# Each expert's output stored by two transfers, one per half of the columns

## What was changed

The store of an expert's output is issued as two DMAs, one for each half of the columns: partitions 0 to 63 of the buffer go to columns 0 to 511 of the 64 rows in HBM, partitions 64 to 127 to columns 512 to 1023. Both add 16 to the semaphore on which the one transfer added 16, so that all counts on `st_y` and `st` go up by 32 for each store in place of 16. Bytes, rows, buffers, order and waits are otherwise the same.

```diff
     def store_count(layer, e):
 
-        return 16 * (layer * (NE // NYO) + e // NYO + 1)
+        return 32 * (layer * (NE // NYO) + e // NYO + 1)
...
             for k in range(NYO):
-                pool.wait_ge(st_y[k], 16 * (NE // NYO) * (layer + 1))
+                pool.wait_ge(st_y[k], 32 * (NE // NYO) * (layer + 1))
...
             def store(row0, table, y, done):
 
-                return act.dma_start(table[bass.ds(row0, CAP)].rearrange("j (h n) -> h j n", h=2),
-                                     y).then_inc(done, 16)
+                for h in range(2):
+                    act.dma_start(table[bass.ds(row0, CAP), 512 * h:512 * h + 512], y[CAP * h:CAP * h + CAP]).then_inc(done, 16)
...
                 act.wait_ge(dn_psum, E + 1)
-                wait(act, st_y[b], store_count(layer, e) - 16)
+                wait(act, st_y[b], store_count(layer, e) - 32)
                 copy(YO[0:2 * CAP, b, :], bank[6 + k][0:2 * CAP, :]).then_inc(y_evac, 1)
...
             for k in range(NYO):
-                act.wait_ge(st_y[k], 16 * (NE // NYO) * (layer + 1))
+                act.wait_ge(st_y[k], 32 * (NE // NYO) * (layer + 1))
```

More of the change, by code:

```diff
@@ L401, in experts @@
                 sp.wait_ge(s["dn"], n_more)
-                sp.wait_ge(s["st"], 16 * n_more)
+                sp.wait_ge(s["st"], 32 * n_more)
             with sp.Else():
@@ L534, in experts @@
                             bounds_check=NTOK - 1, oob_is_err=False).then_inc(s["gath"], 16)
-                pool.wait_ge(s["st"], 16 * n_more)
+                pool.wait_ge(s["st"], 32 * n_more)
             with pool.Else():
@@ L758, in experts @@
                         act.wait_ge(s["dn"], n + 1)
-                        act.wait_ge(s["st"], 16 * n)
+                        act.wait_ge(s["st"], 32 * n)
                         copy(YO[0:2 * CAP, 0, :], bank[6][0:2 * CAP, :]).then_inc(s["y"], 1)
@@ L762, in experts @@
                         store(n * CAP, ymore_d[layer], YO[0:2 * CAP, 0, :], s["st"])
-                act.wait_ge(s["st"], 16 * n_more)
+                act.wait_ge(s["st"], 32 * n_more)
             with act.Else():
@@ L1097, in experts @@
                         V_.tensor_copy(HT[:, 0, :, :], bank[4][:, 0:FC * CAP].rearrange("p (f n) -> p f n", f=FC)).then_inc(s["hTe"], 1)
-                dve.wait_ge(s["st"], 16 * n_more)
+                dve.wait_ge(s["st"], 32 * n_more)
             with dve.Else():
@@ L1507, in experts @@
                         down(HT[:, 0, :, :], WD[0], bank[6]).then_inc(s["dn"], 1)
-                pe.wait_ge(s["st"], 16 * n_more)
+                pe.wait_ge(s["st"], 32 * n_more)
             with pe.Else():
```

## The computation

```python
def block_ffn(args):
    xb, e = args
    hdn = jax.nn.silu(xb @ w_gate[e]) * (xb @ w_up[e])
    return hdn @ w_down[e]
```

## The kernel as it stood

| | us |
|---|---|
| time, median of 3 runs (1828.82 to 1835.73) | 1829.36 |
| the profiled execution's own time | 1830.99 |
| its span, first to last instruction | 1829.3 |
| PE busy | 1320.9 (72%) |
| DVE busy | 333.2 (18%) |
| ACT busy | 201.1 (11%) |
| POOL busy | 94.5 (5%) |

### Its profile

How to read it: one execution, slowest core, us unless ns; L and a number is a source line. 1 busy time by engine, 2 the same in 40 slices (tenths; PEclk the granted TensorE clock), 3 DMA queues, 4 the chain that set the end, 5 groups by cost and what they waited for, 6 DMA issues and landing times.

```text
span 1829.3 us, 14683 instructions
## 1 busy us (share of the span) xinstructions
PE 1320.9 (72%) x5744; PEld 609.6 (33%) x5744; DVE 333.2 (18%) x1056; ACT 201.1 (11%) x457; POOL 94.5 (5%) x132
## 2 busy tenths in 40 slices
PE   5998998797666677667662998697746776677580
PEld 3674544332222222222221774332312222222230
DVE  0017435310000110010004224411001001110004
ACT  1113321010000100000011001011000000000010
POOL 1000211000000000000002000100000000000002
PEclk9985599698878888788885998698877888888885
DMA  9542238699867887788746333499985877887742
GB/s 224 200 163 61 67 116 329 248 401 421 332 270 297 351 349 303 298 351 330 309 189 209 152 138 154 183 380 421 383 327 226 341 323 301 356 349 299 314 190 90
DMA packets 101882, 491.27 MB, mean 269 GB/s; under 512 B 12623, under 2 KB 21999, under 8 KB 85428
## 3 DMA queue, kind: packets, MB, share of 16 engines
q1 hardware_dynamic: 80772, 452.70, 61.9%
q10 hardware_dynamic: 13840, 25.12, 4.5%
q0 software_dynamic: 7200, 12.49, 2.2%
HBM read 476.93 MB, written 25.40 MB: 275 GB/s over the span
## 4 chain that ended last, share of the span: by engine, by line
ACTq 49%; PE 31%; DMA 6%; DVE 4%; ACT 4%; issue 4%; POOL 1%; POOLq 0%; SPq 0%; DVEq 0%
ACTq L708 48%; PE bank L1532 5%; PE bank L1416 5%; PE bank L1189 4%; ACT mem L572 3%; DMA mem<-w_exp_up 3%; PE bank L1267 3%; PE bank L1431 3%; PE bank L1151 3%; DMA slot_out<-mem 1%; PE bank L1187 1%; PE bank L1242 1%; PE bank L1224 1%; PE bank L1419 1%; ACTq L624 1%
## 5 line engine op out<-in xcount | busy, mean ns | idle before, releaser
L1419 PE MATMUL bank<-mem 128*64 128x512 f32 x1024 | 549.7, 699 | 16.8 <-DMA mem<-w_exp_up 16.8
L1416 PE MATMUL bank<-mem 128*64 128x512 f32 x1024 | 550.8, 699 | 5.3 <-ACT mem L572 3.0
L1151 PE MATMUL bank<-mem 128*128 128x128 f32 (+4 forms) x798 | 133.4, 310 | 413.0 <-DVE mem L1075 318.9
L1151 PEld LDWEIGHTS bank<-mem 128*128 128x128 f32 (+4 forms) x798 | 98.4, 182 | 516.4 <-issue 413.9
L1416 PEld LDWEIGHTS bank<-mem 128*64 128x64 f32 x1024 | 157.5, 161 | 318.4 <-issue 307.8
L1431 PE MATMUL bank<-mem 128*64 128x512 f32 x1024 | 236.9, 605 | 2.1 <-DVE mem L1080 2.1
L1075 DVE TENSOR_TENSOR mem<-mem,bank 64x512 f32<-64x512 f32 x64 | 44.2, 691 | 1007.9 <-ACT mem L575 1007.9
L1419 PEld LDWEIGHTS bank<-mem 128*64 128x64 f32 x1024 | 158.0, 161 | 44.0 <-issue 22.7
L572 ACT COPY mem<-bank 128x512 f32<-128x512 f32 (+8 forms) x275 | 124.9, 492 | 426.0 <-PE bank L1151 162.4
L575 ACT ACTIVATE mem<-bank 64x512 f32<-64x512 f32 x64 | 37.6, 588 | 1056.7 <-issue 913.6
L1431 PEld LDWEIGHTS bank<-mem 128*64 128x64 f32 x1024 | 69.1, 138 | 122.1 <-issue 115.7
(11 more groups left out here) (170 smaller groups left out, 609.4 us busy)
## 6 DMA issues: line engine op xcount, KB each, us to landing
mem<-w_exp_gate SPq DMA_DIRECT2D x64, 2048.0 KB, 17.4
mem<-w_exp_up SPq DMA_DIRECT2D x64, 2048.0 KB, 22.5
mem<-w_exp_down SPq DMA_DIRECT2D x64, 2048.0 KB, 13.2
slot_out<-mem ACTq DMA_DIRECT2D x64, 256.0 KB
mem<-w_conv_in SPq DMA_DIRECT2D x6, 2048.0 KB, 15.6
mem<-w_attn_in SPq DMA_DIRECT2D x5, 2048.0 KB, 24.4
mem<-w_attn_out SPq DMA_DIRECT2D x1, 4096.0 KB, 14.2
mem<-cache_k_a SPq DMA_DIRECT2D x16, 256.0 KB, 2.6
```

What stands on the lines that cost most here:

```text
L1151: return nc.tensor.transpose(out, in_, ID[0:n, 0:n] if n is not None else ID[CAP:2 * CAP, CAP:2 * CAP])
L1416: mm(out[0:CAP, :], x[:, c, :], wg[:, c, :], start=c == 0, stop=c == DC - 1)
L1419: last = mm(out[CAP:2 * CAP, :], x[:, c, :], wu[:, c, :], start=c == 0, stop=c == DC - 1)
```

## A guess before measuring

The prediction took the two DMA engines carrying the stores as the bound, reaching PE through ACT's blocked issue. Its sum: 1830.99 - 129 (layer 0) - 124 (layer 1) - 20 (last stores' landing) = 1557 us, range 1530 to 1652.

## Timing with the edit

| | before, us | changed, us |
|---|---|---|
| median of 3 runs | 1829.36 | 1571.82 (1569.54 to 1574.84) |
| the profiled execution's own time | 1830.99 | 1569.54 |
| its span | 1829.3 | 1567.8 |
| silu of expert 6 to that of expert 31, per expert, layer 0 / 1 | 20.4 / 20.2 | 15.8 / 15.9 |

What follows compares the result with a forecast made beforehand.

Steps and rivals of the forecast that it cites:

- Two of the sixteen: Expert stages before the change: each store runs on only two of 16 DMA engines, about 25 GB/s each; 20.4 us per expert.
- ACT's blocked issue: At the store, 48% of the chain: how the two full DMA engines reach PE, not the bound itself.
- I take 16: At the changed store: it uses all 16 engines, 0.41 MB on each per expert, as new_v_a_prompt's landing time suggests.
- Don't bother: At the store: the skill's rule on two transfers to disjoint partition halves; by it the change gives nothing, 1831 us.
- The new bound: Expert stages after the change: bytes over 16 engines at 422 GB/s, 15.6 us per expert; saves 129 and 124 us.
- Rival A: Expert stages' loads: the stream doesn't hold 422 GB/s; at 354, 80 us more in each layer, 1717 us; chance 4%.
- Rival B: Expert stages: TensorE's clock falls at each wait and it becomes the bound, 18.8 us per expert, 1717 us; chance 3%.
- Rival C: At the store: it isn't spread, both halves go over the same two engines, 1831 us; chance 4%.
- D: At the store's issue: the price is per instruction, so two issues hold ACT twice; slower, 2721 us; chance 2%.
- 1.5 more for slow starts: Gate and up of expert 31: 1.5 us added to 6.9 because TensorE's clock falls while waiting, making 8.4 us.
- The landing of the last store: End of each layer: last store's issue to POOL's gather shrinks to 3.8 us; saves 14 + 6 = 20 us.
- The second issue: At each store: 64 more issues at 0.50 us, nearly all hidden under PE's products; uncovered they would cost 32 us.

Runs made afterwards that it cites:

- K = 2: Changed kernel with each store's 64 HBM rows in layer 1 named as 2 x 32, making 2 the outermost dimension; 1694.67 us.

## Review

### Why the prediction was right, and where it was off

**The bound of before.** "Two of the sixteen" stands: with two engines, in two transfers and from either queue, the pace of before comes back (20.2 to 20.4 us per expert, 19.6 with K = 2); with four and eight the same rate of one engine gives the pace. That ACT's blocked issue is only how the bound reaches TensorE stands too, and more sharply: take ACT's away, and SP is held in its place and the time is the same.

**What the change does.** "I take 16" stands. The Trainium skill's rule, "DMA: Bandwidth & Descriptors", the section on the increment of 16, that the outermost dimension of both sides sets the number of engines, agrees with every shape whose engines could be counted here: 12.0, 12.1 and 12.8% of 16 for 2, 25.0% for 4, 48.2% for 8, 86.1% for 16. Its "Don't bother" with two transfers for two halves is right in what it says, since one spread transfer (1568.53 us) and two do the same; it doesn't speak of a first transfer that isn't spread.

**The new bound.** 422 GB/s was the rate taken; 420 to 422 was measured over 400 us. Rival A falls. The Trainium skill's 358 GB/s for a core's share of HBM (same page, Specifications) is passed by 17 to 18% in every full stretch. Rival B falls: TensorE's granted clock rose from 0.83 to 0.89 of full speed over the span. Its waits for w_exp_up are 4.0 us at the longest and 99.6 us over 46 times, 2.2 on the mean. I had 3.6 for each expert before the lower clock was priced, and 2.1 with it (15.6 less 13.5). Rival C falls with the 13.8 engines at work from 833.5 us, and C and D with the issues of 1.07 us at most. For D there is one direct row: SP was held for 4.11 us at a load while ACT's two issues took 1.10 us at 432.52.

```profile
432.32 4.11 SPq L377 DMA_DIRECT2D mem<-w_exp_gate  x1
```

**The sum**, term by term. The profiled execution took 1569.5 us where 1557 was forecast:

| term | forecast, us | measured, us | off by |
|---|---|---|---|
| first silu of layer 0 | 352.6 | 355.8 | +3.2 |
| from it to the last w_exp_up | 453.4 | 460.6 | +7.2 |
| from there to the last silu | 8.4 | 7.1 | -1.3 |
| last silu to last store | 8.6 | 8.6 | 0 |
| last store to gather, layer 0 | 3.8 | 3.9 | +0.1 |
| from the gather to the first silu of layer 1 | 219.1 | 216.8 | -2.3 |
| first silu to last store, layer 1 | 472.5 | 476.2 | +3.7 |
| last store to gather, layer 1 | 3.8 | 4.8 | +1.0 |

These give 11.6 of the 12.5 us. (The rounded terms of the prediction's last line make 1558; with their decimals, 129.3, 124.2 and 20.2, it is 1557.2.) The first row is between executions (349.6 to 358.5 in three of the same kernel). The mis-sized step is the landing of the last loads: the prediction took them as landed once their bytes were through. The distance of the two was right. The last w_exp_up was issued at 785.07 us, the last w_exp_down at 797.19, and their rows give the us to landing:

```profile
DMA to landing us min/median/max: 31.2/31.2/31.2
DMA to landing us min/median/max: 24.8/24.8/24.8
```

They land at 816.3 and 822.0, 5.7 us apart where 5 was said, but the second 11 us after the forecast 811. Of that, 3.2 us are the later start. About 5 are this: by 811 us SP's queue had moved 180.24 MB, all that stood up to the last up load (29 x 6.29 less 2.10 is 180.35), and TensorE was let go only at 816.34.

```profile
q1 hardware_dynamic: 23194, 180.24, 95.0%
```

The remaining 2 to 3 us are 0.7 MB more of stores and gathers by then, and 421 GB/s in place of 422. The kernel before had shown the lag: its last w_exp_down, issued at 913.32 us, took 17.8 us to land, so it landed at 931.1, while the earlier trace rows end at 927.

```profile
DMA to landing us min/median/max: 17.8/17.8/17.8
```

Where the lag comes from shows at the end of layer 1, where no load stands behind the last one. There the last w_exp_up lands at 1511.5 us and the last w_exp_down at 1517.2. Between them, from 1511.6 to 1517.1:

```profile
q1 hardware_dynamic: 172, 0.66, 29.6%
```

Of the 2.1 MB of the last load two thirds were through before the load ahead of it was complete, and the rest took 5.5 us on 4.7 engines on the mean. So the 16 engines don't keep step. That fits a load that is complete only when the slowest of its engines is, while the others are already at the next one.

"1.5 more for slow starts" wasn't needed at this expert, whose wait was 1.90 us: the starts after 816.34 are at the upper level. One expert earlier, after a wait of 2.30 us at 800.84, the starts from 801.84 to 804.40 were 0.85 apart, at the lower.

The landing of the last store (20 us saved) came at 14.0 + 5.2 = 19 us. The second issue cost nothing that shows; four transfers confirm it.

### What to carry to other kernels

When an engine is held at issuing a DMA, don't look for the price of the issue: look for a stretch in which only that queue runs, and read its share of the 16 engines. Put a dimension that 16 divides outermost on both sides of a transfer (lengths of 2, 4 and 8 put 2.0, 4.0 and 7.7 engines to work here), and add up the bytes of the busiest engine, not of the mean one; an uneven small stream (4% of the bytes here) took a quarter off the bandwidth of all, 316 GB/s from 500 to 900 us of the kernel before against 422. Moving such a transfer to another queue only moves the wait.

```profile
500.00:900.00 400.00, 263.48 (x1114) 94.30 (x1114) 37.96 (x110) 32.39 (x59) 8.89 (x9) 0.82 0.78 316
```

### What was not expected of the hardware

- An issuing engine is held once enough of its stores' pieces wait: at 1 KB a piece the second expert's store was held (21.43 us for the pair), at 2 KB the fifth (16.13). 285 and 269 pieces were left when these issues ended, though 0.29 and 0.55 MB. What sets that number is not shown; with K = 2 it was 199 to 224.
- A full engine shows in two ways: with two engines as held issues, with four as late weights and issues of 0.62 us at most.
- A full engine moved 26 to 27 GB/s in all four mixes of weights and stores, and 16 together 420 to 422 GB/s for 400 us. With stores of 1 KB pieces alone it was 22 (0.64 MB in 15 us on 12.1% of 16), with 2 KB pieces alone 24 (0.61 MB in 13 us on 12.0%).
- A load of 2 MB, when another stands behind it on the same queue, was complete about 5 us after its bytes were through on the mean at the end of a layer, and about 1 us after for the first load of layer 0 (2.28 MB moved from 355.7 to 363.2 us, the 2.1 MB landed at 364.1). The bytes of the last load of layer 1, two thirds through while the load ahead was still incomplete, show engines out of step; which ones, and why, no row shows.
